# Float32r products that read their moving operand, and write their bank, from the last column to the first

## The chip, the cores and the metric

One core of one Trainium2 chip. The metric is the device time of one execution in microseconds; the time given is the median of three runs. Below, PE (or TensorE) is the engine of the matrix products, PEld its weight loads, DVE VectorE, ACT ScalarE, POOL GpSimd, SP the queue that issues the loads.

## The reference

Three transformer-like blocks over 512 tokens of width 1024, in float32. The first has a bidirectional mLSTM, a 2-D neighbourhood attention and a cross attention to 256 memory tokens, whose outputs are gated and merged, and a feed-forward part with a depthwise convolution. The second has a short convolution and the third an attention with forgetting, each with a feed-forward part of width 2816. Nearly all of the arithmetic is in linear layers such as

```python
def conv_glu_ffn(h, w_up, w_conv, b_conv, w_down):
    a, u = jnp.split(h @ w_up, 2, axis=-1)
    return (jax.nn.gelu(dwconv3(a, w_conv, b_conv)) * u) @ w_down
```

with `w_up` of 1024 x 5632 and `w_down` of 2816 x 1024.

## The kernel before

Activations lie with the features on the 128 partitions and the tokens along the row: a block of 128 features is one tile of 128 x 512. A linear layer is cut into units. A unit makes 128 output features for all 512 tokens: it takes 128 x 1024 weights (the down layers 7 or 8 blocks at a time, the branch layers 4) and sums over the blocks in one PSUM bank.

Products run in float32r, a float32 type with a shortened mantissa that TensorE takes in one pass. To keep float32's accuracy each operand is held as a high and a low part, both float32r: XH and XL, MH and ML (memory), YH and YL (branches), GH and GL (merged), FH and FL (feed-forward), AH and AL (in AHL) for activations, WH and WL for weights. A block k of a unit is three products, all with the weights stationary (128 x 128) and the activations moving (128 x 512, for the memory 128 x 256): WH·XH, WH·XL, WL·XH. In `unit` these are L1652, L1653 and L1654; a unit of 8 blocks is 24 products into one bank. The last of them adds to the semaphore `unit_done`. The two banks LB alternate from unit to unit, and `lin_free` says that the reader of a bank is done.

The same three products stand in `part` of `linear` (L1889 to L1891, for the first two units of some layers), in the start of the kernel (L1828, L1831, L1837, an order written out by hand; L1849, L1850, L1853), in `bout` (L2049 to L2051) and `bout_ends` (L2062, L2063, L2066), and two of them in `gate_unit` (L1770, L1771) and `forget_unit` (L1949, L1950, with 48 stationary columns). Other products are float32r too but are not of this kind: `value_blocks` (L1965 to L1967) holds the activations stationary and moves the weights; `norm` (L1671, L1672) and `f_sums` (L2036, L2038) have constant stationary operands. Attention runs in plain float32: its scores (L1790, L1786, L1802, L1992), transposes (L1741, L2004, L1729) and products with the values (L1706, L1761, L2018). One plain float32 product is two passes, each with its own row in the profile.

Weights come from HBM through SP into a ring RAW of four units; ACT copies a unit to WH (L655), POOL makes WL = RAW - WH in four pieces of 256 columns (L519), and TensorE waits for `lo_ready`. DVE reads the banks when a unit is full: residual sums (L1399) and the feed-forward's two halves (L1429, L1434). All waits of TensorE ahead of a unit are for whole tiles of 512 columns: a block of the activations, a unit of the weights, a free bank.

Of the kernel before, what the change touches and what calls it, by code (L numbers as in the profile page):

```python
# [18 lines left out]
P = 128  # L19
D = 1024  # L20
KB = D // P
# [6 lines left out]
NSLOT = 4  # L28
# [160 lines left out]
def two_blocks(nc, A, out):  # L189
# [1444 lines left out]
    def _(pe):  # L1634
        mm = nc.tensor.matmul

        def unit(u0, j, i, per, kc, xh, xl, k0, dst, start=True, stop=True, width=S, ready=None, halfway=None):


            s = (u0 + j) % NSLOT  # L1640
            pe.wait_ge(lo_ready, i * per + (u0 + j + 1))
            for k in range(kc):
                if halfway and k == kc // 2:
                    halfway()
                if ready:
                    pe.wait_ge(ready[0], ready[1] + k + 1)
                w = slice(k * P, (k + 1) * P)
                if isinstance(xh, list):
                    a, b = xh[k0 + k][:, 0:width], xl[k0 + k][:, 0:width]
                else:  # L1650
                    a, b = xh[:, k0 + k, 0:width], xl[:, k0 + k, 0:width]
                mm(dst[:, 0:width], WH[:, s, w], a, start=start and k == 0, stop=False)  # L1652
                mm(dst[:, 0:width], WH[:, s, w], b, start=False, stop=False)  # L1653
                last = mm(dst[:, 0:width], WL[:, s, w], a, start=False, stop=stop and k == kc - 1)  # L1654
            last.then_inc(unit_done, 1)

        def norm(name, src, width, total):
# [107 lines left out]
        def gate_unit(u, dst):  # L1765

            pe.wait_ge(lo_ready, u + 1)
            for k in range(KB):
                w = slice(k * P, (k + 1) * P)
                mm(dst[:], WH[:, u % NSLOT, w], XH[:, k, :], start=k == 0, stop=False)  # L1770
                last = mm(dst[:], WH[:, u % NSLOT, w], XL[:, k, :], start=False, stop=k == KB - 1)  # L1771
            last.then_inc(unit_done, 1)

        for t, (un, st) in enumerate(SLOTS):
# [37 lines left out]
            if un:  # L1812
                o = LEV[un]
                if un not in (("nav", 0), ("xq", 0)):
                    pe.wait_ge(lin_free, o + 1)
                if un == ("memk", 0):
                    norm("mem", TD[:, 0:M], M, SPL["mem"] + KB)
                if t == 0:
                    for n, (tt, part, ks) in enumerate(START_ORDER):
                        bb = mixer_bank(LEV[SLOTS[tt][0]])  # L1820
                        if part == "h":
                            pe.wait_ge(hi_ready, tt + 1)
                        for k in ks:
                            w = slice(k * P, (k + 1) * P)
                            ends = n == START_LAST[tt] and k == KB - 1
                            if part == "h":
                                pe.wait_ge(xh_ready, k + 1)
                                last = mm(bb[:], WH[:, tt, w], XH[:, k, :], start=k == 0, stop=False)  # L1828
                            elif part == "l":
                                pe.wait_ge(split_ready, k + 1)  # L1830
                                last = mm(bb[:], WH[:, tt, w], XL[:, k, :], start=False, stop=ends)  # L1831
                            else:
                                if tt < 2 and k < KB - 2:
                                    pe.wait_ge(first_lo[tt], k // 2 + 1)
                                else:
                                    pe.wait_ge(lo_ready, tt + 1)
                                last = mm(bb[:], WL[:, tt, w], XH[:, k, :], start=False, stop=ends)  # L1837
                        if n == START_LAST[tt]:
                            last.then_inc(unit_done, 1)
                        if (tt, part) == (2, "l"):  # L1840
                            norm("x", SS[:], S, SPL["x"] + KB)
                elif t < 3:
                    pass
                elif t < 5:
                    b = mixer_bank(o)
                    pe.wait_ge(hi_ready, t + 1)
                    for k in range(KB):
                        w = slice(k * P, (k + 1) * P)
                        mm(b[:], WH[:, t % NSLOT, w], XH[:, k, :], start=k == 0, stop=False)  # L1849
                        mm(b[:], WH[:, t % NSLOT, w], XL[:, k, :], start=False, stop=False)  # L1850
                    pe.wait_ge(lo_ready, t + 1)
                    for k in range(KB):
                        last = mm(b[:], WL[:, t % NSLOT, k * P:(k + 1) * P], XH[:, k, :], start=False, stop=k == KB - 1)  # L1853
                    last.then_inc(unit_done, 1)
                elif un[0] in ("memk", "memv"):
                    unit(0, UIDX[un], 0, 0, KB, MH, ML, 0, LB[o % 2], width=M)
                elif un[0] == "gate":
                    gate_unit(UIDX[un], LB[o % 2])
                else:
                    unit(0, UIDX[un], 0, 0, KB, XH, XL, 0, mixer_bank(o))  # L1860
# [14 lines left out]
        def linear(name, iters, per, xh, xl, ready, norm_of=None, halfway=None, two=0):  # L1875


            def part(j, k0, k1):

                s = (U[name] + j) % NSLOT  # L1880
                bank_ = LB[(O[name] + j) % 2]
                if k0 == 0:
                    pe.wait_ge(lin_free, O[name] + j + 1)
                    pe.wait_ge(lo_ready, U[name] + j + 1)
                for k in range(k0, k1):
                    pe.wait_ge(ready[0], ready[1] + k + 1)
                    w = slice(k * P, (k + 1) * P)
                    a, b = (xh[k][:], xl[k][:]) if isinstance(xh, list) else (xh[:, k, :], xl[:, k, :])
                    mm(bank_[:], WH[:, s, w], a, start=k == 0, stop=False)  # L1889
                    mm(bank_[:], WH[:, s, w], b, start=False, stop=False)  # L1890
                    last = mm(bank_[:], WL[:, s, w], a, start=False, stop=k == KB - 1)  # L1891
                if k1 == KB:
                    last.then_inc(unit_done, 1)

            def two_units():

                part(0, 0, KB - 1)
                part(1, 0, two)
                part(0, KB - 1, KB)
                if norm_of:  # L1900
                    norm(norm_of, SS[:], S, SPL[norm_of] + KB)
                part(1, two, KB)

            def body(i, first):
                if first and two:
                    two_units()
                for j in range(2 if first and two else 0, per):
                    pe.wait_ge(lin_free, i * per + (O[name] + j + 1))
                    if first and j == 0:
                        unit(U[name], j, i, per, KB, xh, xl, 0, LB[O[name] % 2], ready=ready,  # L1910
                             halfway=halfway)
                        if norm_of:
                            norm(norm_of, SS[:], S, SPL[norm_of] + KB)
                    else:
                        unit(U[name], j, i, per, KB, xh, xl, 0, LB[(O[name] + j) % 2])

            body(0, True)
            with pe.Fori(1, iters) as i:
                body(i, False)
# [21 lines left out]
        def forget_unit():  # L1941
# [4 lines left out]
            for k in range(KB):  # L1946
                pe.wait_ge(ready, have + k + 1)
                w = slice(k * P, k * P + 48)
                mm(LB[O["f"] % 2][0:48, :], WH[:, s, w], XH[:, k, :], start=k == 0, stop=False)  # L1949
                last = mm(LB[O["f"] % 2][0:48, :], WH[:, s, w], XL[:, k, :], start=False, stop=k == KB - 1)  # L1950
            last.then_inc(unit_done, 1)

        def value_blocks(h, u, blocks):
# [86 lines left out]
        def bout(n, k0, k1):  # L2040
# [4 lines left out]
            for k in range(k0, k1):  # L2045
                if n == 0 or k == FA_LAST - 1:
                    pe.wait_ge(ol_ready, k + 1)
                w = slice(k * P, (k + 1) * P)
                mm(BOUT[n][:], WH[:, slot, w], AH[:, k, :], start=k == 0, stop=False)  # L2049
                mm(BOUT[n][:], WH[:, slot, w], AL[:, k, :], start=False, stop=False)  # L2050
                last = mm(BOUT[n][:], WL[:, slot, w], AH[:, k, :], start=False, stop=k == KB - 1)  # L2051
            if k1 == KB:
                last.then_inc(unit_done, 1)
            elif k1 == KB - 1 and n < NSLOT:
# [2 lines left out]
        def bout_ends():  # L2057
# [1 line left out]
            k = KB - 1  # L2059
            pe.wait_ge(oh_ready, KB)  # L2060
            for n in range(NSLOT):
                mm(BOUT[n][:], WEH[:, n, :], AH[:, k, :], start=False, stop=False)  # L2062
                mm(BOUT[n][:], WEL[:, n, :], AH[:, k, :], start=False, stop=False)  # L2063
            pe.wait_ge(ol_ready, KB)
            for n in range(NSLOT):
                mm(BOUT[n][:], WEH[:, n, :], AL[:, k, :], start=False, stop=True).then_inc(unit_done, 1)  # L2066

        for t in range(TB):
            last = mm(bank[6][:, 2 * t:2 * t + 2], SS[:, t * P:(t + 1) * P], ONES[:, 0:2], start=True, stop=True)
# [149 lines left out]
```

## Time and profile before

| | |
|---|---|
| median of 3 runs | 2099.25 us (2098.92 to 2099.32) |
| span of the profiled execution | 2098.1 us, 1.15 us under the median |
| instructions in the profile | 29633 |
| TensorE busy | 2090.3 us, 9860 matmuls |
| granted clock of TensorE, mean | 1.000 |
| POOL, DVE, ACT busy | 1164.5, 972.7, 884.3 us |
| mean rate of the DMA queues | 97 GB/s |

The profile is one execution taken by the hardware profiler; its span runs from the first to the last instruction, and the time of a run is slightly longer. Matmuls overlap: the row of one shows a duration that reaches from its start to its modelled end, and the next starts before that end. So the rate of TensorE is read from the distance between starts in the timeline, and the busy time counts overlapping rows once.

### The profile page before, as it was taken

The page shows a single profiled execution, that of the slowest core. Times are in us where ns is not written, and L with a number is a line of the kernel's source. Part 1 is how long each engine was busy: PE and PEld are TensorE (multiplying, and loading weights), DVE is VectorE, ACT ScalarE, POOL GpSimd, SP SyncE. Part 2 cuts the span into 40 slices and gives each one's busy share as a digit, 9 for nine tenths or more (in the row PEclk, how much of TensorE's full clock was granted, in tenths as well). Part 3 has the DMA queues.
Part 4 walks back from the last instruction along what each step waited for, and adds up shares of the span by engine and source line. Part 5 has one row for each costly group of instructions (what it writes and reads, how often), then busy time and mean ns, then how long its engine had stood idle before and what let it go on. Part 6 is the DMA issues. An engine that isn't in the chain of part 4 may idle for free.

```text
span 2098.1 us, 29633 instructions
## 1 busy us (share of the span) xinstructions
PE 2090.3 (100%) x9860; PEld 1709.4 (81%) x9860; DVE 972.7 (46%) x1682; ACT 884.3 (42%) x1355; POOL 1164.5 (56%) x1554
## 2 busy tenths in 40 slices
PE   9999999999999999999999999999999999999999
PEld 7788888888888888888888888888777778888887
DVE  6567564334455551234445544213377755545300
ACT  5544556223434343332244344224466655434321
POOL 8553346556555556555455656565544536556653
PEclk9999999999999999999999999999999999999999
DMA  6333222323332333323233333333322213333332
GB/s 234 119 99 114 63 64 70 106 78 123 92 100 93 96 94 102 95 91 100 91 101 100 96 94 89 108 94 101 111 81 81 81 61 101 100 100 90 103 92 76
DMA packets 62667, 203.70 MB, mean 97 GB/s; under 512 B 7056, under 2 KB 8720, under 8 KB 62576
## 3 DMA queue, kind: packets, MB, share of 16 engines
q1 hardware_dynamic: 60624, 201.54, 30.9%
q10 hardware_dynamic: 1952, 0.99, 0.2%
q8 instruction: 52, 0.85, 0.2%
q14 instruction: 39, 0.32, 0.0%
HBM read 199.42 MB, written 2.26 MB: 96 GB/s over the span
## 4 chain that ended last, share of the span: by engine, by line
PE 98%; DVE 1%; DMA 0%; DVEq 0%; ACT 0%; issue 0%; ACTq 0%; SPq 0%
PE bank L1652 28%; PE bank L1654 28%; PE bank L1653 28%; PE bank L1992 1%; PE bank L2018 1%; PE bank L1761 1%; PE bank L2004 1%; PE bank L1706 1%; PE bank L1965 1%; PE bank L1967 1%; PE bank L1966 1%; PE bank L1891 1%; PE bank L1889 1%; PE bank L1890 1%; PE bank L2049 1%; PE bank L1802 1%
## 5 line engine op out<-in xcount | busy, mean ns | idle before, releaser
L519 POOL TENSOR_TENSOR WL<-RAW,WH 128x256 fp32r<-128x256 f32 x1424 | 1105.8, 809 | 865.7 <-ACT WH L655 858.8
L1652 PE MATMUL bank<-XH,WH 128*128 128x512 f32 x1688 | 661.2, 392 | 0.3 <-DVE FG L1571 0.3
L1654 PE MATMUL bank<-XH,WL 128*128 128x512 f32 x1688 | 657.2, 389 | 0.0
L1653 PE MATMUL bank<-XL,WH 128*128 128x512 f32 x1688 | 656.9, 389 | 0.0
L655 ACT ACTIVATE WH<-RAW 128x1024 fp32r<-128x1024 f32 (+1 forms) x366 | 372.9, 1023 | 236.1 <-PE bank L1654 208.4
L1652 PEld LDWEIGHTS bank<-XH,WH 128*128 128x128 f32 x1688 | 316.9, 188 | 68.4 <-issue 2.8
L1654 PEld LDWEIGHTS bank<-XH,WL 128*128 128x128 f32 x1688 | 316.9, 188 | 66.7
L1653 PEld LDWEIGHTS bank<-XL,WH 128*128 128x128 f32 x1688 | 317.0, 188 | 64.5
L1652 PE MATMUL bank<-FH,WH 128*128 128x512 f32 x528 | 205.4, 389 | 0.0
L1653 PE MATMUL bank<-FL,WH 128*128 128x512 f32 x528 | 205.4, 389 | 0.0
L1654 PE MATMUL bank<-FH,WL 128*128 128x512 f32 x528 | 205.4, 389 | 0.0
L1399 DVE TENSOR_TENSOR X<-X,bank 128x512 f32 (+1 forms) x48 | 32.9, 685 | 292.4 <-PE bank L1654 283.9
L882 ACT ACTIVATE TD<-TC 128x512 f32<-128x512 f32 x66 | 41.7, 632 | 278.0 <-DVE TC L1143 188.0
L1143 DVE SCALAR_TENSOR_TENSOR TC<-TA,PAR,TC 128x511 f32<-128x511 f32 (+1 forms) x134 | 108.9, 813 | 22.4 <-issue 21.8
L1653 PEld LDWEIGHTS bank<-FL,WH 128*128 128x128 f32 x528 | 99.1, 188 | 20.7
L1654 PEld LDWEIGHTS bank<-FH,WL 128*128 128x128 f32 x528 | 99.1, 188 | 20.7
L1652 PEld LDWEIGHTS bank<-FH,WH 128*128 128x128 f32 x528 | 99.1, 188 | 20.4
L1429 DVE TENSOR_TENSOR TA<-bank,R 128x512 f32<-128x512 f32 x66 | 45.6, 691 | 124.1 <-PE bank L1654 116.1
L1434 DVE TENSOR_TENSOR TE<-bank,R 128x512 f32<-128x512 f32 x66 | 45.6, 691 | 110.0 <-PE bank L1654 110.0
L885 ACT ACTIVATE FH<-TA 128x512 f32 x66 | 41.8, 633 | 126.3 <-DVE TA L1438 126.3
L1440 DVE TENSOR_TENSOR FL<-TA,FH 128x512 f32 x66 | 60.1, 911 | 61.7 <-ACT FH L885 61.7
L849 ACT ACTIVATE XH<-X,PAR (+1 forms) x40 | 29.0, 724 | 134.9 <-DVE X L1399 134.9
(336 smaller groups left out, 2618.5 us busy)
## 6 DMA issues: line engine op xcount, KB each, us to landing
RAW<-in_w_up SPq DMA_DIRECT2D x132, 512.0 KB, 3.5
RAW<-in_w_att SPq DMA_DIRECT2D x50, 512.0 KB, 3.6
RAW<-in_w_down SPq DMA_DIRECT2D x48, 448.0 KB, 3.2
RAW<-in_w_down SPq DMA_DIRECT2D x24, 512.0 KB, 3.5
RAW<-in_w_ain SPq DMA_DIRECT2D x24, 512.0 KB, 3.4
RAW<-in_w_fa SPq DMA_DIRECT2D x24, 512.0 KB, 3.6
RAW<-in_w_mrg SPq DMA_DIRECT2D x15, 512.0 KB, 3.9
RAW<-in_w_mrg SPq DMA_DIRECT2D x24, 256.0 KB, 2.7
```

Source lines behind the costliest of these rows:

```text
L519: last = nc.gpsimd.tensor_tensor(WL[:, s, w], RAW[:, s, w], WH[:, s, w].bitcast(F32), ALU.subtract)
L655: A_(WH[:, s, w], RAW[:, s, w], ACT.Copy).then_inc(hi_ready, 1)
L882: A_(TD[:], TC[:], fn).then_inc(glu_ready, 1)
L885: A_(blk(FH, i * 2 + n), TA[:], ACT.Copy).then_inc(ffh_ready, 1)
L1143: last = v.scalar_tensor_tensor(out=TC[:, -d:S], in0=c[:, 0:S + d], scalar=w[k], in1=TC[:, -d:S], op0=ALU.mult, op1=ALU.add)
L1399: v.tensor_tensor(blk(X, nn), blk(X, nn), b[:], ALU.add).then_inc(lin_free, 1)
L1429: v.tensor_tensor(TA[:], LB[0 if (O[name] % 2) == 0 else 1][:], R[:], ALU.mult)\
L1434: v.tensor_tensor(TE[:], LB[1 if (O[name] % 2) == 0 else 0][:], R[:], ALU.mult)\
L1440: v.tensor_tensor(blk(FL, nn), TA[:], blk(FH, nn).bitcast(F32), ALU.subtract).then_inc(ffl_ready, 1)
L1652: mm(dst[:, 0:width], WH[:, s, w], a, start=start and k == 0, stop=False)
L1653: mm(dst[:, 0:width], WH[:, s, w], b, start=False, stop=False)
L1654: last = mm(dst[:, 0:width], WL[:, s, w], a, start=False, stop=stop and k == kc - 1)
```

## The change

A helper `lin` takes the place of `mm` in all products named above that have stationary weights. It gives the same operands, with the moving one and the output both in descending order of columns, so that column c of the operand still goes to column c of the bank. `value_blocks`, `norm`, `f_sums` and the plain float32 products keep `mm`.

```diff
+        def lin(dst, w, x, start, stop):
+
+            return mm(dst[:, ::-1], w, x[:, ::-1], start=start, stop=stop)
+
...
-                mm(dst[:, 0:width], WH[:, s, w], a, start=start and k == 0, stop=False)
-                mm(dst[:, 0:width], WH[:, s, w], b, start=False, stop=False)
-                last = mm(dst[:, 0:width], WL[:, s, w], a, start=False, stop=stop and k == kc - 1)
+                lin(dst[:, 0:width], WH[:, s, w], a, start=start and k == 0, stop=False)
+                lin(dst[:, 0:width], WH[:, s, w], b, start=False, stop=False)
+                last = lin(dst[:, 0:width], WL[:, s, w], a, start=False, stop=stop and k == kc - 1)
...
-                    mm(bank_[:], WH[:, s, w], a, start=k == 0, stop=False)
-                    mm(bank_[:], WH[:, s, w], b, start=False, stop=False)
-                    last = mm(bank_[:], WL[:, s, w], a, start=False, stop=k == KB - 1)
+                    lin(bank_[:], WH[:, s, w], a, start=k == 0, stop=False)
+                    lin(bank_[:], WH[:, s, w], b, start=False, stop=False)
+                    last = lin(bank_[:], WL[:, s, w], a, start=False, stop=k == KB - 1)
...
```

The rest of the diff is the same replacement of `mm` by `lin` at L1770 and L1771, L1828, L1831 and L1837, L1849, L1850 and L1853, L1949 and L1950, L2049 to L2051, and L2062, L2063 and L2066.

## Rows read from the trace of the kernel before

**Rows 1.** Head of the page: span, then busy time of each engine.

```profile
span 2098.1 us, 29633 instructions
PE 2090.3 (100%) x9860; PEld 1709.4 (81%) x9860; DVE 972.7 (46%) x1682; ACT 884.3 (42%) x1355; POOL 1164.5 (56%) x1554
```

**Rows 2.** Span and mean granted clock of TensorE.

```profile
core 0: 2098.1 us, clock 1.000
```

**Rows 3.** Chain of work that ended last: by engine, by line.

```profile
PE 98%; DVE 1%; DMA 0%; DVEq 0%; ACT 0%; issue 0%; ACTq 0%; SPq 0%
PE bank L1652 28%; PE bank L1654 28%; PE bank L1653 28%; PE bank L1992 1%; PE bank L2018 1%; PE bank L1761 1%; PE bank L2004 1%; PE bank L1706 1%; PE bank L1965 1%; PE bank L1967 1%; PE bank L1966 1%; PE bank L1891 1%; PE bank L1889 1%; PE bank L1890 1%; PE bank L2049 1%; PE bank L1802 1%
```

**Rows 4.** Busy time by stretch (start:end, length, engines, clock, DMA).

```profile
400.00:1400.00 1000.00, 999.56 (x4404) 826.08 (x4403) 416.00 (x543) 365.34 (x429) 578.99 (x753) 1.00 0.32 97
...
sum 2098.00, PE 2090.33 PEld 1709.37 DVE 972.73 ACT 884.31 POOL 1164.49; mean PE 522.58 PEld 427.34 DVE 243.18 ACT 221.08 POOL 291.12
```

**Rows 5.** Timeline near 1000 us: start, us, engine, line, shapes.

```profile
999.83 0.39 PE L1654 MATMUL bank<-XH,WL 128*128 128x512 f32 x1
999.83 0.19 PEld L1652 LDWEIGHTS bank<-XH,WH 128*128 128x128 f32 x1
1000.06 0.39 PE L1652 MATMUL bank<-XH,WH 128*128 128x512 f32 x1
...
1003.91 0.39 PE L1654 MATMUL bank<-XH,WL 128*128 128x512 f32 x1
```

**Rows 6.** Timeline of 256-column products, first and last of 21.

```profile
88.10 0.28 PE L1652 MATMUL bank<-MH,WH 128*128 128x256 f32 x1
...
90.50 0.28 PE L1654 MATMUL bank<-MH,WL 128*128 128x256 f32 x1
```

**Rows 7.** Whole span, matmuls and loads of L1652 alone, then of L1889.

```profile
0.00:2098.10 2098.10, 1012.11 (x2600) 488.29 (x2600) 1.00 0.31 97
0.00:2098.10 2098.10, 25.32 (x64) 12.02 (x64) 1.00 0.31 97
```

**Rows 8.** Groups by line and shape: the other edited places, first line of each.

```profile
L2049 PE MATMUL bank<-AHL,WH 128*128 128x512 f32 x60 | 24.1, 402 | 0.0
...
L1828 PE MATMUL bank<-XH,WH 128*128 128x512 f32 x24 | 7.5, 401 | 0.9 <-ACT XH L685 0.9
...
L1849 PE MATMUL bank<-XH,WH 128*128 128x512 f32 x16 | 6.4, 398 | 0.0
...
L1770 PE MATMUL bank<-XH,WH 128*128 128x512 f32 x8 | 3.2, 406 | 0.0
L1949 PE MATMUL bank<-XH,WH 128*48 128x512 f32 x8 | 3.2, 399 | 0.0
...
L2062 PE MATMUL bank<-AHL,WEH 128*128 128x512 f32 x4 | 1.7, 420 | 0.0
```

**Rows 9.** Groups of the page: busy us, mean ns of one, idle before.

```profile
L1653 PE MATMUL bank<-XL,WH 128*128 128x512 f32 x1688 | 656.9, 389 | 0.0
...
L1652 PEld LDWEIGHTS bank<-XH,WH 128*128 128x128 f32 x1688 | 316.9, 188 | 68.4 <-issue 2.8
```

**Rows 10.** Timeline of the mLSTM scores: one plain float32 product, two passes.

```profile
230.32 1.02 PE L1802 MATMUL bank<-Q,K 128*128 128x512 f32 x2
```

**Rows 11.** Line L1802: durations min/median/max in ns, first and last start.

```profile
L1802 PE MATMUL bank<-Q,K x32: 590/591/667, 214.2 to 329.7; 128*128 128x512 f32 x32
```

**Rows 12.** Timeline of the forget unit, first and last of 16 products.

```profile
1440.38 0.40 PE L1949 MATMUL bank<-XH,WH 128*48 128x512 f32 x1
...
1443.91 0.40 PE L1950 MATMUL bank<-XL,WH 128*48 128x512 f32 x1
```

**Rows 13.** POOL's group of the low weights.

```profile
L519 POOL TENSOR_TENSOR WL<-RAW,WH 128x256 fp32r<-128x256 f32 x1424 | 1105.8, 809 | 865.7 <-ACT WH L655 858.8
```

**Rows 14.** What TensorE waited for, longest of its rows: us, times, longest.

```profile
PE bank L1676 <- DVE KN L1073: 1.3, 1, 1.3
```

More of the change, by code:

```diff
@@ L1769, in gate_unit @@
                 w = slice(k * P, (k + 1) * P)
-                mm(dst[:], WH[:, u % NSLOT, w], XH[:, k, :], start=k == 0, stop=False)
-                last = mm(dst[:], WH[:, u % NSLOT, w], XL[:, k, :], start=False, stop=k == KB - 1)
+                lin(dst[:], WH[:, u % NSLOT, w], XH[:, k, :], start=k == 0, stop=False)
+                last = lin(dst[:], WH[:, u % NSLOT, w], XL[:, k, :], start=False, stop=k == KB - 1)
             last.then_inc(unit_done, 1)
@@ L1827, in _ @@
                                 pe.wait_ge(xh_ready, k + 1)
-                                last = mm(bb[:], WH[:, tt, w], XH[:, k, :], start=k == 0, stop=False)
+                                last = lin(bb[:], WH[:, tt, w], XH[:, k, :], start=k == 0, stop=False)
                             elif part == "l":
                                 pe.wait_ge(split_ready, k + 1)
-                                last = mm(bb[:], WH[:, tt, w], XL[:, k, :], start=False, stop=ends)
+                                last = lin(bb[:], WH[:, tt, w], XL[:, k, :], start=False, stop=ends)
                             else:
@@ L1836, in _ @@
                                     pe.wait_ge(lo_ready, tt + 1)
-                                last = mm(bb[:], WL[:, tt, w], XH[:, k, :], start=False, stop=ends)
+                                last = lin(bb[:], WL[:, tt, w], XH[:, k, :], start=False, stop=ends)
                         if n == START_LAST[tt]:
@@ L1848, in _ @@
                         w = slice(k * P, (k + 1) * P)
-                        mm(b[:], WH[:, t % NSLOT, w], XH[:, k, :], start=k == 0, stop=False)
-                        mm(b[:], WH[:, t % NSLOT, w], XL[:, k, :], start=False, stop=False)
+                        lin(b[:], WH[:, t % NSLOT, w], XH[:, k, :], start=k == 0, stop=False)
+                        lin(b[:], WH[:, t % NSLOT, w], XL[:, k, :], start=False, stop=False)
                     pe.wait_ge(lo_ready, t + 1)
                     for k in range(KB):
-                        last = mm(b[:], WL[:, t % NSLOT, k * P:(k + 1) * P], XH[:, k, :], start=False, stop=k == KB - 1)
+                        last = lin(b[:], WL[:, t % NSLOT, k * P:(k + 1) * P], XH[:, k, :], start=False, stop=k == KB - 1)
                     last.then_inc(unit_done, 1)
@@ L1948, in forget_unit @@
                 w = slice(k * P, k * P + 48)
-                mm(LB[O["f"] % 2][0:48, :], WH[:, s, w], XH[:, k, :], start=k == 0, stop=False)
-                last = mm(LB[O["f"] % 2][0:48, :], WH[:, s, w], XL[:, k, :], start=False, stop=k == KB - 1)
+                lin(LB[O["f"] % 2][0:48, :], WH[:, s, w], XH[:, k, :], start=k == 0, stop=False)
+                last = lin(LB[O["f"] % 2][0:48, :], WH[:, s, w], XL[:, k, :], start=False, stop=k == KB - 1)
             last.then_inc(unit_done, 1)
@@ L2048, in bout @@
                 w = slice(k * P, (k + 1) * P)
-                mm(BOUT[n][:], WH[:, slot, w], AH[:, k, :], start=k == 0, stop=False)
-                mm(BOUT[n][:], WH[:, slot, w], AL[:, k, :], start=False, stop=False)
-                last = mm(BOUT[n][:], WL[:, slot, w], AH[:, k, :], start=False, stop=k == KB - 1)
+                lin(BOUT[n][:], WH[:, slot, w], AH[:, k, :], start=k == 0, stop=False)
+                lin(BOUT[n][:], WH[:, slot, w], AL[:, k, :], start=False, stop=False)
+                last = lin(BOUT[n][:], WL[:, slot, w], AH[:, k, :], start=False, stop=k == KB - 1)
             if k1 == KB:
@@ L2061, in bout_ends @@
             for n in range(NSLOT):
-                mm(BOUT[n][:], WEH[:, n, :], AH[:, k, :], start=False, stop=False)
-                mm(BOUT[n][:], WEL[:, n, :], AH[:, k, :], start=False, stop=False)
+                lin(BOUT[n][:], WEH[:, n, :], AH[:, k, :], start=False, stop=False)
+                lin(BOUT[n][:], WEL[:, n, :], AH[:, k, :], start=False, stop=False)
             pe.wait_ge(ol_ready, KB)
             for n in range(NSLOT):
-                mm(BOUT[n][:], WEH[:, n, :], AL[:, k, :], start=False, stop=True).then_inc(unit_done, 1)
+                lin(BOUT[n][:], WEH[:, n, :], AL[:, k, :], start=False, stop=True).then_inc(unit_done, 1)
         for t in range(TB):
```

## The prediction

> **What bounds the kernel now.** I read the head of the page first: TensorE is busy 2090.3 of 2098.1 us, and no other engine is above 56% [rows 1]. The granted clock is 1.000 over the span, that is its upper level, 2.4 GHz, so no time is to be had from the clock [rows 2]. The chain of waits is TensorE for 98%, and 3 x 28 = 84% of the span lies on the three lines of `unit` [rows 3]. So this is a kernel in which one engine issues products one behind the other, and its time is the number of products times the distance from one start to the next. Stage by stage it is the same: in the long middle stage TensorE has 999.56 of 1000 us, while DVE, ACT and POOL have 416, 365 and 579 [rows 4].
>
> The number to read is therefore the distance between starts, not the duration of one matmul. A product of 512 columns is shown with 0.39 us, but the next one starts long before its end. From 999.83 to 1003.91 us lie 18 distances: 4.08 / 18 = 226.7 ns [rows 5]. Products of 256 columns follow each other from 88.10 to 90.50 us in 20 distances, 120.0 ns each [rows 6]. The difference, 106.7 ns for 256 columns, is 0.417 ns a column, which is one column per cycle at the granted level. What is left over is the same for both widths: 226.7 - 512 x 0.417 = **13.3 ns that each product costs beyond its columns**. That is 6% of the distance, and the columns themselves are already at the array's rate. Only these two parts can change: the rate per column and the fixed part.
>
> **The change, part by part.** It removes no instruction, adds none and moves none. Each product of the named kind keeps its weights, its operand tile and its bank; its moving pattern starts at the last column and steps down, and so does its output. How many are these? L1652 issues 2600, and L1653 and L1654 follow it one for one: 7800 [rows 7]. `linear`'s parts have 64 x 3, `bout` 60 x 3 [rows 7, 8], the start 24 x 3 and 16 x 3, the gate unit 8 x 2, the forget unit 8 x 2, the last piece of `bout` 4 x 3 [rows 8]. Together 7800 + 192 + 180 + 72 + 48 + 16 + 16 + 12 = **8336** products; 192 of them (64 x 3, the memory units) have 256 columns, and 8144 have 512. At 226.7 and 120.0 ns they take 1846 + 23 = 1869 us, 89% of the span. One nanosecond on each is 8.3 us. About 0.2% of the time, 4 us, is what a measurement of this kernel can tell from no change: half a nanosecond per product.
>
> The weight loads are not edited. Each starts with the product before it [rows 5] and takes 188 ns [rows 9], inside the 226.7. The semaphores stay with the same instructions: a product waits for its whole block of 512 columns, and the readers of a bank wait for the last product of the unit and then read it all, so it doesn't matter to them in which order its columns came. Banks alternate between units, and the order inside a bank meets no other engine. These parts cost nothing, and what covers them is the semaphore at the unit's end, which the change leaves where it is. Queues of SP, POOL, ACT and DVE are passed by nothing.
>
> So the sum has one unknown, the distance between two descending products. No product in this trace reads downward, so I bound it from the nearest rows. From below: the columns alone, 213.4 ns, with the fixed part gone; 8336 x 13.3 = 111 us less, 1987 us of span. From above: plain float32 passes, which on this engine take twice as long per column: two of them of 512 columns take 1.02 us from the first start to the last end [rows 10] and one lasts 591 ns [rows 11], so the distance is 1.02 - 0.59 = 0.43 us. That is 202 ns more, by the more exact durations, 591 - 389 ns [rows 9, 11]. For 8144 products 1645 us, for the 192 narrow ones half of that each, 19 us: 3762 us of span. Between ends that far apart I take the row that is nearest: the same float32r product with the same tiles, of which only the order of addresses differs, 226.7 ns. Two neighbouring columns are still neighbours in memory, in the same tile and bank; nothing in the fixed part is seen to depend on where a product's addresses start: with XH and XL behind each other the distance stays the same, and the fixed part is one at both widths [rows 5, 6]. **The sum is 2098.1 + 0 = 2098.1 us** against the profiled execution's own span; the median of the runs, 2099.25, lies 1.15 us above it, so I forecast 2099.
>
> **The rivals.** *Half rate (slower).* Descending addresses may lose whatever lets this engine read or write two 4-byte elements for every one that the plain float32 pass takes. Place: every one of the 8336 products; price: 202 ns each, 3763 us; it decides as soon as the pair of columns is formed by position in memory rather than in the stream. For it speaks that a 4-byte operand does run at half rate in one mode here [rows 10]; against it, that this mode also computes something else, so its rate need not be the port's. The Trainium skill (PSUM — Partial Sum Buffer, Specifications) says that any non-contiguous access pattern slows matmuls significantly, the bank being organised in 8-byte lines; whether a step of minus one counts as such it does not say, and no run here shows it. By that rule, taken literally, the time would be this rival's; taken by lines, a descending run still fills every line with two columns in a row and the forecast stands. Chance 0.16.
>
> *A larger fixed part (slower).* The rate holds, but a descending pattern takes longer to start. The nearest row of a product with a larger fixed part is the forget unit's, with 48 stationary columns: from 1440.38 to 1443.91 us lie 15 distances of 235 ns [rows 12], 8.6 ns above the usual. On 8336 products that is 72 us: 2171 us. Chance 0.14, most of it below that price.
>
> *A smaller fixed part (faster).* The columns are already at the array's rate, so the 13.3 ns may lie in how one operand's read or one bank's write hands over to the next; the order of addresses could touch this. If all of it went, 111 us: 1988; if half, 2044. For it: it is a cost that every float32r product pays, and nothing else on the chain stands behind it. Against it: consecutive products already go to unrelated addresses (XH, XL, XH), and the distance doesn't move. What would be late next: POOL needs 4 pieces of 809 ns, 3.2 us, for the low weights of a unit [rows 13], whose 24 products would take 24 x 213.4 = 5.1 us instead of 5.4, and the longest wait of TensorE is now 1.3 us and for DVE [rows 14], so the gain would stay. The Trainium skill (TensorE: Matmul & The Clock Gate, "Wait — 56ns, not 53.3ns?") gives about 2.5 ns of fixed cost per matmul of another type; this trace has 13.3, so the trace disagrees for float32r. By that figure the faster end would be 8336 x 10.8 = 90 us less. Chance 0.28.
>
> *The change doesn't do what it says:* reversing both sides could be undone on the way to the instruction, and the product would be the old one. That gives the forecast's time and is in its chance.
>
> **How the numbers follow.** No change 0.42, with a range of its own of 2095 to 2103 us; faster 0.28; slower 0.30 (0.16 + 0.14). The likeliest is no change, 2099 us. The range takes the lower bound of the unknown, 1988, and on the other side the fixed part of the 48-column row, rounded down to 2165, since most of that rival lies below its price; half rate, 0.16, is left out, with a little of the larger fixed part.
>
> **What would show it.** In the changed profile I look at the same stretch near 1000 us: 18 distances in 4.08 us is the forecast; 7.7 us would be half rate; 3.84 us the fixed part gone. The mean of L1652 and L1653 should stay near 390 ns, its share of the chain at 28%, weight loads at 188 ns, plain float32 passes and the products with stationary activations (L1965 to L1967, not edited) where they were. A distance that moved only on the edited lines and not on L1965 to L1967 would prove the direction at work. The prediction is wrong if it moves by over half a nanosecond; it is wrong in its reasoning if the time moves while the distance does not.

## The result and the profile after

The changed kernel takes 2149.95 us (2149.72 to 2150.16), the kernel before 2099.28 us beside it: a ratio of 1.0241, 95% interval 1.0227 to 1.0256. It is slower by 50.7 us, where no change was forecast; the time lies inside the stated range.

The head of the changed kernel's page, then the first entries of its chain by line:

```profile
span 2148.4 us, 29633 instructions
PE 2141.7 (100%) x9860; PEld 1712.4 (80%) x9860; DVE 974.7 (45%) x1682; ACT 883.6 (41%) x1355; POOL 1148.8 (53%) x1554
...
PE 99%; DVE 0%; ACT 0%; issue 0%; ACTq 0%; DVEq 0%
PE bank L1639 90%; PE bank L1996 1%; PE bank L2022 1%; PE bank L1765 1%; PE bank L2008 1%; PE bank L1710 1%; PE bank L1969 1%; PE bank L1970 1%; PE bank L1971 1%; PE bank L1806 1%; PE bank L1745 0%; PE bank L1794 0%; PE bank L1790 0%; PE bank L1680 0%; PE bank L1733 0%; PE bank L2042 0%
```

All edited products now have the helper's line, L1639; unedited lines have moved by four. Against [rows 1, 3] what is new is TensorE's busy time, 51.4 us longer. The number of instructions is the same, no wait has been added, and the other engines have the same instructions to run (POOL is busy 15.7 us less, but the chain is TensorE for 99%). The timeline near 1000 us shows where the time is, first and 21st start:

```profile
999.62 0.40 PE L1639 MATMUL bank<-XH,WL 128*128 128x512 f32 x1
...
1004.29 0.40 PE L1639 MATMUL bank<-XL,WH 128*128 128x512 f32 x1
```

20 distances in 4.67 us are 233.5 ns, against 226.7 in [rows 5]. The two traces have their 9860 matmuls in the same order, so distances can be set against each other one by one: of the edited products of 512 columns, 8050 have a distance of at most 245 ns in both traces, and its mean went from 226.98 to 233.35 ns, 6.37 ns each, 51 us. The rest are the places where another kind of product follows. Not all widths moved. Products of 256 columns, first and last of 15, and the forget unit, first and last of 16:

```profile
89.42 0.28 PE L1639 MATMUL bank<-MH,WH 128*128 128x256 f32 x1
...
91.08 0.28 PE L1639 MATMUL bank<-MH,WL 128*128 128x256 f32 x1
...
1475.99 0.40 PE L1639 MATMUL bank<-XH,WH 128*48 128x512 f32 x1
...
1479.49 0.40 PE L1639 MATMUL bank<-XL,WH 128*48 128x512 f32 x1
```

1.66 / 14 = 118.6 ns where it was 120.0 [rows 6], and 3.50 / 15 = 233.3 where it was 235 [rows 12]. So the cost is neither one per product nor one per column, and the product that was long before didn't get longer. The groups by line and shape show the unedited ones where they were; the first line is of the kernel before, the rest of the changed one:

```profile
L1965 PE MATMUL bank<-WH,XH 128*128 128x512 f32 x64 | 25.0, 391 | 0.0
```

```profile
L1639 PE MATMUL bank<-XL,WH 128*128 128x512 f32 x1768 | 699.8, 397 | 0.0
...
L1969 PE MATMUL bank<-WH,XH 128*128 128x512 f32 x64 | 25.0, 391 | 0.0
...
L1806 PE MATMUL bank<-Q,K 128*128 128x512 f32 x32 | 16.3, 592 | 0.0
```

The edited product has 397 ns instead of 389 [rows 9]; L1969, the products with stationary activations, has the 391 ns it had as L1965, and the plain float32 pass 592 ns, 591 before [rows 11]. The starts of the products with stationary activations are 227.5 ns apart before and 227.6 after. So the sign that the prediction named came: the distance moved on the edited lines alone.

### The profile page after: what moved, and what is told of

It is laid out like the page before. It is cut to its first block, busy times and chain, and to the rows that moved or that the text cites. A ratio compares the mean times of both kernels' runs of the same rounds, so it can differ in the third digit from the quotient of the medians.

```text
span 2148.4 us, 29633 instructions
## 1 busy us (share of the span) xinstructions
PE 2141.7 (100%) x9860; PEld 1712.4 (80%) x9860; DVE 974.7 (45%) x1682; ACT 883.6 (41%) x1355; POOL 1148.8 (53%) x1554
## 4 chain that ended last, share of the span: by engine, by line
PE 99%; DVE 0%; ACT 0%; issue 0%; ACTq 0%; DVEq 0%
PE bank L1639 90%; PE bank L1996 1%; PE bank L2022 1%; PE bank L1765 1%; PE bank L2008 1%; PE bank L1710 1%; PE bank L1969 1%; PE bank L1970 1%; PE bank L1971 1%; PE bank L1806 1%; PE bank L1745 0%; PE bank L1794 0%; PE bank L1790 0%; PE bank L1680 0%; PE bank L1733 0%; PE bank L2042 0%
## 5 line engine op out<-in xcount | busy, mean ns | idle before, releaser
L519 POOL TENSOR_TENSOR WL<-RAW,WH 128x256 fp32r<-128x256 f32 x1424 | 1090.3, 797 | 929.4 <-ACT WH L655 924.2
L1639 PE MATMUL bank<-XH,WH 128*128 128x512 f32 x1776 | 708.5, 400 | 0.3 <-DVE FG L1571 0.3
L1639 PE MATMUL bank<-XL,WH 128*128 128x512 f32 x1776 | 703.0, 397 | 0.0
L1639 PE MATMUL bank<-XH,WL 128*128 128x512 f32 x1760 | 694.8, 398 | 0.0
L1639 PEld LDWEIGHTS bank<-XH,WH 128*128 128x128 f32 x1776 | 333.4, 188 | 84.5 <-issue 3.9
L1639 PEld LDWEIGHTS bank<-XL,WH 128*128 128x128 f32 x1776 | 333.5, 188 | 79.2 <-issue 0.2
L1639 PEld LDWEIGHTS bank<-XH,WL 128*128 128x128 f32 x1760 | 330.9, 188 | 80.3 <-issue 0.5
L1639 PE MATMUL bank<-FL,WH 128*128 128x512 f32 x528 | 209.8, 397 | 0.0
L1639 PE MATMUL bank<-FH,WL 128*128 128x512 f32 x528 | 209.8, 397 | 0.0
L1639 PE MATMUL bank<-FH,WH 128*128 128x512 f32 x528 | 209.8, 397 | 0.0
L1639 PE MATMUL bank<-AHL,WH 128*128 128x512 f32 x504 | 161.3, 402 | 0.5 <-DVE FQ L1512 0.3
L1639 PEld LDWEIGHTS bank<-AHL,WH 128*128 128x128 f32 x504 | 92.9, 188 | 32.7 <-issue 9.6
L1639 PEld LDWEIGHTS bank<-FH,WL 128*128 128x128 f32 x528 | 99.3, 188 | 24.0
L1639 PEld LDWEIGHTS bank<-FH,WH 128*128 128x128 f32 x528 | 99.3, 188 | 23.9
L1639 PEld LDWEIGHTS bank<-FL,WH 128*128 128x128 f32 x528 | 99.3, 188 | 23.9
```

The costliest lines, as they stand in the source:

```text
L519: last = nc.gpsimd.tensor_tensor(WL[:, s, w], RAW[:, s, w], WH[:, s, w].bitcast(F32), ALU.subtract)
L1639: return mm(dst[:, ::-1], w, x[:, ::-1], start=start, stop=stop)
```

## The experiments

**Which side costs: trains of products.** This kernel leaves out the whole computation; each line of code issues 49 products behind each other.

```diff
+        for n in range(N): last = mm(B[0][:], w(n), x(n), start=n == 0, stop=n == N - 1)
+        for n in range(N): last = mm(B[1][:, ::-1], w(n), x(n)[:, ::-1], start=n == 0, stop=n == N - 1)
+        for n in range(N): last = mm(B[2][:], w(n), x(n)[:, ::-1], start=n == 0, stop=n == N - 1)
+        for n in range(N): last = mm(B[3][:, ::-1], w(n), x(n), start=n == 0, stop=n == N - 1)
...
```

> A kernel that leaves out the whole computation and only measures: trains of 49 products each, one line of code per train, that differ in the direction of the moving read and of the bank's write, in width, in stationary columns, in the address of the weights and in type. The distance is read from each line's busy time, (busy - one duration) / 48. Theory R (the read): a descending moving read costs 6.6 ns per product of 512 columns, so the trains 'descending read only' and 'both' stand at 233 ns and 'descending write only' at 227 ns. Theory W (the write): 'write only' at 233, 'read only' at 227. Theory M (the mismatch with the weight load): the cost hangs on how the addresses of the weights and of the moving operand run against each other, so that shifting the weights by 2 to 64 columns, or giving all products the same weights or the same moving tile, moves the distance by several ns in the descending trains; R and W expect no move. A rival on width: the cost is one per product (R and W: descending 128, 256 and 384 columns are 6.6 ns longer too), against the 256-column products of the changed kernel, whose mean distance is not longer than before.

The busy time of one line in the whole span, in this order: ascending, both sides descending, read only, write only, directions in turn. (A row has the stretch and its length, the busy time of PE and of PEld with the number of instructions, the granted clock, the DMA share and GB/s.)

```profile
0.00:700.90 700.90, 11.27 (x49) 9.20 (x49) 1.00 0.03 9
0.00:700.90 700.90, 11.60 (x49) 9.21 (x49) 1.00 0.03 9
0.00:700.90 700.90, 11.60 (x49) 9.21 (x49) 1.00 0.03 9
0.00:700.90 700.90, 11.29 (x49) 9.20 (x49) 1.00 0.03 9
0.00:700.90 700.90, 11.45 (x49) 9.21 (x49) 1.00 0.03 9
```

Less one duration and over 48: 226.7, 233.4, 233.4, 227 and 230 ns. (Below, a train's distance is the mean distance between its starts from the ninth product on.) The read carries it all, the write nothing, as theory R had it. Two other answers were not foreseen. Theories R and W had the same cost at each width; instead, descending adds nothing at 128 and 320 columns (111.7 and 146.7 either way), takes 1.7 ns off at 256 (120.0 to 118.3) and adds 4.4 at 384. And the ascending train moved when the weights' columns were taken from another place: 230.7 ns with the weights 2 columns further on, 233.4 with 4, 233.3 with 8 and 16, 226.7 again with 64; the descending train stayed at 233.3 for all of these. Giving all products the same weights or the same moving tile changed nothing in either direction. Plain float32 (429.2) and bfloat16 (215.8) had the same distance in both directions. Theory M had expected the weights' place to count in the descending trains; there it did not, but it does where the read ascends.

**The read alone and the write alone, in the kernel.** Kernel before, with one side reversed in the up and down layers and DVE reading those banks backwards:

```diff
+        def one(dst, w, x, start, stop):
+            return mm(dst, w, x[:, ::-1], start=start, stop=stop)
...
-                    v.tensor_tensor(TA[:], LB[0 if (O[name] % 2) == 0 else 1][:], R[:], ALU.mult)\
+                    v.tensor_tensor(TA[:], LB[0 if (O[name] % 2) == 0 else 1][:, ::-1], R[:], ALU.mult)\
```

> The kernel before, with the up and down layers alone (44 x 24 + 24 x 22 = 1584 products each time, three times: 4752) reading their moving operand from the last column and writing the bank in ascending order, so that the bank holds the tokens backwards and DVE reads it backwards. Theory R (the descending read costs 6.6 ns): 2099 + 4752 x 0.0066 = 2130 us. Theory W (the descending write costs it): 2099 us. Both needed: 2099 us.

> The same 4752 products read in ascending order and write their bank from the last column; DVE reads the bank backwards as in the run before. Theory R: 2099 us. Theory W: 2130 us. Both needed: 2099 us. If both runs stood at 2130, DVE's backward read or either side alone would carry it.

Measured: 2130.85 us for the read (ratio 1.0150, 1.0120 to 1.0179), 2099.20 us for the write (0.9999, 0.9988 to 1.0010). Groups of the first and then of the second kernel:

```profile
L1638 PE MATMUL bank<-FH,WH 128*128 128x512 f32 x528 | 209.8, 397 | 0.0
...
L1434 DVE TENSOR_TENSOR TE<-bank,R 128x512 f32<-128x512 f32 x66 | 45.6, 691 | 125.7 <-PE bank L1638 125.7
```

```profile
L1638 PE MATMUL bank<-FH,WH 128*128 128x512 f32 x528 | 205.4, 389 | 0.0
...
L1434 DVE TENSOR_TENSOR TE<-bank,R 128x512 f32<-128x512 f32 x66 | 45.6, 691 | 108.9 <-PE bank L1638 108.9
```

Theory R holds to within 1 us, in the kernel too; DVE reads a bank backwards in the 691 ns that it had forwards in the kernel before, and only waits longer for TensorE where that is slower.

**Places.** More trains: the start of the moving operand shifted by m columns and that of the weights by w, and the order turned inside blocks or by whole blocks. The tiles of these trains start a multiple of 256 bytes apart, and the places are counted from their starts.

```diff
+        for n in range(N): last = mm(B[4][:], WH[:, n % 4, n // 4 % 7 * P + 16:n // 4 % 7 * P + 16 + 128], XW[:, n // 3 % 4, 0:0 + 512], start=n == 0, stop=n == N - 1)
...
+        for n in range(N): last = mm(B[3][:], w(n), x(n).rearrange('p (a b) -> p a b', b=64)[:, :, ::-1], start=n == 0, stop=n == N - 1)
+        for n in range(N): last = mm(B[4][:], w(n), x(n).rearrange('p (a b) -> p a b', b=64)[:, ::-1, :], start=n == 0, stop=n == N - 1)
```

> Trains of 49 products alone again, the rest of the computation left out. In the first trains the weights' place mattered in ascending trains (at 0 or 64 columns 226.7 ns, at 4 to 16 columns 233.4) and not in descending ones (233.3 everywhere). Theory C (the two reads, of moving operand and of weights, meet in SBUF, and their relative place decides): shifting moving operand and weights by the same 16, 32 or 48 columns gives 226.7 again when ascending, and some pair of places gives 226.7 when descending. Theory A (each read has its own alignment of 64 columns, independent of the other): with weights at 0, ascending stays 226.7 for a moving operand at any place, or is 233 at every place that is not a multiple of 64, and the place of the weights adds its own; descending stays 233.3 at all 16 pairs. Theory B (blocks): if the order of whole blocks costs, reversing blocks of 4 to 128 columns with ascending columns inside costs as much as full reversal from some block size down; if the order inside a block costs, reversing inside blocks of some size costs 6.6 ns. Swapped pairs and swapped halves cost nothing before, so both are expected to begin between 2 and 256 columns.

Busy time of one line, ascending: m 0 and w 0; m 0, w 16; m 16, w 16; m 16, w 32; m 48, w 48; then descending inside blocks of 64, and blocks of 64 in descending order:

```profile
0.00:874.30 874.30, 11.29 (x49) 9.20 (x49) 1.00 0.02 8
0.00:874.30 874.30, 11.61 (x49) 9.22 (x49) 1.00 0.02 8
0.00:874.30 874.30, 11.29 (x49) 9.20 (x49) 1.00 0.02 8
0.00:874.30 874.30, 11.61 (x49) 9.22 (x49) 1.00 0.02 8
0.00:874.30 874.30, 11.29 (x49) 9.20 (x49) 1.00 0.02 8
0.00:874.30 874.30, 11.60 (x49) 9.22 (x49) 1.00 0.02 8
0.00:874.30 874.30, 11.29 (x49) 9.20 (x49) 1.00 0.02 8
```

All 16 pairs, by the difference of the two places (each row stands for four pairs):

| m - w, in columns, modulo 64 | ascending, ns | descending, ns |
|---|---|---|
| 0 | 226.7 | 233.3 |
| 16 | 228.8 to 228.9 | 233.3 |
| 32 | 232.2 to 232.4 | 233.3, once 236.7 |
| 48 | 233.3 | 233.3 |

In ascending trains with places that are multiples of 16 columns only the difference counts, as theory C says: shifting both by the same amount restores 226.7. Its other half, that a descending read would find a place of its own with 226.7, did not come true. Theory B: turning the order of blocks costs nothing for blocks of 64 and 128, turning the columns inside them costs the full 6.6 ns; inside blocks of 4 it costs nothing, inside blocks of 16 even 40 ns. What counts is thus the order within 64 columns, 256 bytes, but not within 4 columns, 16 bytes. The difference modulo 64 columns is not the whole rule, though. Ascending again, the weights 127 columns late and the moving operand 1 column late have the same difference, 1; the third row is a tile put at a fixed address, 150 KiB, read in ascending order:

```profile
0.00:874.30 874.30, 11.59 (x49) 9.20 (x49) 1.00 0.02 8
0.00:874.30 874.30, 11.76 (x49) 9.20 (x49) 1.00 0.02 8
0.00:874.30 874.30, 11.59 (x49) 9.20 (x49) 1.00 0.02 8
```

These are 233.3, 236.7 and 233.3 ns. In the same way the weights 4 columns late gave 233.4 ns in the first trains, and a moving operand 60 columns late, the same difference, 226.7 in the scan below. The tile at the fixed address had 240.0 ns when read in descending order, which none of the 16 pairs has; its place relative to the weights is not on record. What else counts stays open. A finer scan and two kernels followed.

> Trains of 37 products alone, the rest of the computation left out: the moving operand at each of 64 places (0 to 63 columns past a multiple of 256 bytes), ascending and descending, with the weights at a multiple of 256 bytes. Theory C (two reads that meet, a period of 64 columns): ascending moves between about 226.7 ns (places 0 and 63) and 237, with no jump of rate; descending between 233 and 240. Open, and to be told by this run: whether any place, in either direction, lies below 226.7 ns. If one does, the kernel before isn't at the best place.

Busy time of one train of 37, ascending at places 0, 5 and 7, descending at 0 and 31:

```profile
0.00:1161.70 1161.70, 8.55 (x37) 6.94 (x37) 1.00 0.02 6
0.00:1161.70 1161.70, 9.04 (x37) 7.13 (x37) 1.00 0.02 6
0.00:1161.70 1161.70, 8.55 (x37) 6.92 (x37) 1.00 0.02 6
0.00:1161.70 1161.70, 8.80 (x37) 6.95 (x37) 1.00 0.02 6
0.00:1161.70 1161.70, 9.12 (x37) 7.02 (x37) 1.00 0.02 6
```

Ascending goes from 226.6 or 226.7 (places 0, 7, 15, 39, 59, 60 and 63) to 240.1, descending from 233.3 to 242.3, a little past what was expected at the top. No place in either direction lies below the one that the kernel before has.

**Only the weights' place.** The kernel before, all products ascending; two small tiles of 32 bytes move in front of the weights:

```diff
-    MX = fixed("MX", [P, 4])
-    NX = fixed("NX", [P, 4])
...
+    MX = fixed("MX", [P, 4])
+    NX = fixed("NX", [P, 4])
     WH = fixed("WH", [P, NSLOT, UW], F32R)
...
-    zone = (top[0] + line - 1) // line * line
+    zone = (top[0] + 255) // 256 * 256
```

> The kernel before with ascending products; only the weights' tiles WH and WL start 64 bytes later (two small tiles are moved in front of them), while all moving operands stay on multiples of 256 bytes. Theory C, from the train with the weights 16 columns late: 233.3 instead of 226.7 ns, 8144 x 6.6 = 54 us more, and some 2 ns on each of the 192 products of the values: 2150 to 2154 us, the time of the changed kernel without any descending read. Rival D (the direction itself costs, in the address generator): 2099 us.

2149.46 us (ratio 1.0238, 1.0221 to 1.0255), the time of the changed kernel, without one descending address. Its head and two starts, 20 distances apart:

```profile
span 2148.4 us, 29633 instructions
...
999.70 0.40 PE L1652 MATMUL bank<-XH,WH 128*128 128x512 f32 x1
...
1004.36 0.40 PE L1654 MATMUL bank<-XH,WL 128*128 128x512 f32 x1
```

4.66 / 20 = 233.0 ns. The products of the values, which move the weights, went from 227.5 to 229.5 ns, the 2 ns that were expected. Rival D had 2099 us here and misses: a place alone can cost as much as the change did. Whether a downward step costs something too is for the next run.

**Descending by blocks.** The changed kernel with

```diff
-            return mm(dst[:, ::-1], w, x[:, ::-1], start=start, stop=stop)
+            turn = lambda t: t.rearrange("p (a b) -> p a b", b=64)[:, ::-1, :]
+            return mm(turn(dst), w, turn(x), start=start, stop=stop)
```

> The changed kernel with the order of blocks of 64 columns descending and the columns inside each block ascending, on both sides. Theory C (place within 256 bytes decides): back to 226.7 ns, 2099 us. Rival D (descending steps cost, or a pattern with a negative step costs at its start): 2150 us, or something in between if each descending step costs its share.

2099.30 us (ratio 1.0000, 0.9990 to 1.0010). Seven jumps downward in a product of 512 columns, from block to block, cost nothing. In the train that turns 4 columns at a time three steps of four go down, and it had 226.7 ns as well. So it is not the step downward as such that costs, but the order within 256 bytes.

**Is the 13.3 ns of [rows 5, 6] the same thing?** Trains in which one read is held at one column, or is half as wide:

```diff
+        for n in range(N): last = mm(B[1][:], w(n), XW[:, n // 3 % 4, 0:0 + 1].to_broadcast([P, S]), start=n == 0, stop=n == N - 1)
...
```

> Trains of 49 products alone, the rest of the computation left out: the moving read or the weights' read held at one column (step zero), so that it stays at one place in SBUF, or cut to 64 partitions, or both operands in bfloat16. Open is whether the 13.3 ns that the ascending product has beyond its columns are also two reads that meet. Theory C1 (all of it is meeting): with a read held in one place the distance falls toward the 215.8 ns of the bfloat16 train, or rises by more than 20 ns where the held place is the one the other needs; and in bfloat16, whose reads are half as many bytes, no place moves the distance from 215.8. Theory C2 (13.3 ns belong to the float32r product, only the part above them is meeting): no held or narrowed train lies below 226.7 ns.

Busy time of one line: ascending; the same column 512 times; the same 16 columns 32 times; bfloat16 at place 0 and at place 32:

```profile
0.00:282.60 282.60, 11.27 (x49) 9.20 (x49) 1.00 0.06 23
0.00:282.60 282.60, 10.83 (x49) 9.32 (x49) 1.00 0.06 23
0.00:282.60 282.60, 12.02 (x49) 9.30 (x49) 1.00 0.06 23
0.00:282.60 282.60, 10.75 (x49) 4.71 (x49) 1.00 0.06 23
0.00:282.60 282.60, 10.74 (x49) 4.80 (x49) 1.00 0.06 23
```

226.7, 217.8, 241.9, 215.8 and 215.8 ns. With the moving read held still, 8.9 of the 13.3 ns are gone, at all three places tried; bfloat16 does not move with the place at all. C2 falls: most of what I had called the fixed part of a float32r product belongs to the walk of the moving read through its columns. That two reads meet there, as C1 says, is not shown: holding the weights' read instead gave 231 to 232 ns, no gain, and 233.3 when the moving read descends. On 64 partitions the ascending train kept its 226.7 ns.

**An order that meets less?** Held pieces of 4 columns also gave 217.8, so orders were tried that stay at one place modulo 256 bytes for longer.

```diff
+        def o(t, g, c):
+            return t.rearrange("p (a g c) -> p g a c", g=g, c=c)
...
+        for n in range(N): last = mm(o(B[1][:], 16, 4), w(n), o(XW[:, n // 3 % 4, 0:0 + 512], 16, 4), start=n == 0, stop=n == N - 1)
...
```

> Trains of 49 products alone, the rest of the computation left out. The columns are taken in another order: c columns from each block of g x c columns, then the next c of each block ('g16 c4' takes 4 columns of every block of 64, then the next 4), so that the moving read stays at one place within 256 bytes for longer; with the bank written in the same order or in its own. Theory C: 'g16 c4' comes near the train with 4 columns held (217.8 ns) and lies below the 226.7 of the natural order, at most places; orders with a period of 128 bytes lie between or are as long as before. Rival (the order costs address steps, or the bank does not take 4-column pieces at rate): 227 to 240 ns or more, above all where the bank is written in that order too.

Busy time of one line: natural order; g16 c4 on both sides; g4 c4 on both sides; natural read with the bank written in the order g16 c4:

```profile
0.00:683.30 683.30, 11.27 (x49) 9.20 (x49) 1.00 0.03 10
0.00:683.30 683.30, 13.79 (x49) 9.43 (x49) 1.00 0.03 10
0.00:683.30 683.30, 11.25 (x49) 9.20 (x49) 1.00 0.03 10
0.00:683.30 683.30, 11.28 (x49) 9.21 (x49) 1.00 0.03 10
```

A miss: g16 c4 is the worst of the orders in pieces of 4 (277.8 ns), so it seems that different pieces of 16 bytes at the same place modulo 256 bytes are slow when read one after the other; pieces of 2 columns go at less than half rate (487 ns). Of 17 orders that differ from the natural one, one, g4 c4, lies under it, 226.2 ns. The order of the write is free again.

**That order in the kernel.**

```diff
-            return mm(dst[:, ::-1], w, x[:, ::-1], start=start, stop=stop)
+            turn = lambda t: t.rearrange("p (a g c) -> p g a c", g=4, c=4)
+            return mm(turn(dst), w, turn(x), start=start, stop=stop)
```

> The changed kernel with the one order that lay below the natural one in the trains: 4 columns from each 16, then the next 4 of each 16, on both sides ('g4 c4', 226.2 ns in the train against 226.7). Theory C: the trains' distances carry over, 8144 x 0.5 = 4 us less than before, about 2095 us. Rival (the order's distance swings between 220 and 239 ns from product to product, and its mean hangs on the addresses of each tile, so it doesn't carry over): 2099 us or more.

2088.51 us (2084.42 to 2089.21), ratio 0.9944, 0.9931 to 0.9958: faster than the kernel before by 11 us and than the changed one by 61. Theory C had promised 4 us, from the trains; its rival had no gain. Busy time of L1639 in the changed kernel, and of L1640 in the kernel with blocks of 64 (which has the time of the kernel before) and in this one:

```profile
0.00:2148.40 2148.40, 1946.56 (x8336) 1547.62 (x8336) 1.00 0.31 95
```

```profile
0.00:2097.70 2097.70, 1895.18 (x8336) 1545.55 (x8336) 1.00 0.32 97
```

```profile
0.00:2084.70 2084.70, 1881.31 (x8336) 1542.43 (x8336) 1.00 0.32 98
```

(1881.3 - 1895.2) / 8336 is 1.7 ns less per product, where the train had 0.5; the change as it was made is 51.4 us more, 6.2 ns per product. In this kernel distances between neighbours swing from 218 to 239 ns, and the spread of its five runs, 5 us, is wider than that of any other here. Why it gains more than in the train stays open.

## Why the prediction was wrong

- **What bounds the kernel** held: no wait of more than 0.9 us came or went, the time moved with the distance between starts and with nothing else.
- **The count of 8336 products** held exactly, and with it the scale of 8.3 us per nanosecond: 50.7 / 8.336 is 6.1 ns, and the distances show 6.4 on the products of 512 columns and -1.4 on those of 256.
- **The step that failed** is the value taken between the bounds: "nothing in the fixed part is seen to depend on where a product's addresses start". The value taken was the 226.7 ns of ascending products; the descending ones measured 233.35, and e_read_only shows that the read alone does it. The trace could not show it, because XH and XL lie a multiple of 256 bytes apart, as the weights do: in all of the kernel's ordinary products the two reads have one and the same relative place, and the scan shows that it is one of the best in 64. (Nor is the rest the same at each width: the ascending trains of 448, 480 and 496 columns have 16.0 to 16.7 ns beyond their columns.) A quantity that never varies in a trace tells nothing about what it depends on. The 226.7 ns were a favourable alignment, not a property of the product.
- **The weight load** was put at nothing because its 188 ns lie inside the distance [rows 9]. That was wrong of its read where the moving read ascends: moving the weights alone took such trains from 226.7 to as much as 234.3 ns, and the kernel from 2099.28 to 2149.46 us. It overlaps in time, and its place still counts.
- **The row that was misread**, [rows 12], had 235 ns for 48 stationary columns. I used it as the price of a larger fixed part; descending, this very product got shorter, to 233.3. Trains of 32 to 96 stationary columns, at the same places as the full ones, have 230 to 233.4 ns in ascending order and 233.3 in descending order: what makes the narrower product long when ascending is not shown, and it is no measure of what a descending pattern costs. The upper end of the range came from this row, so it is luck that the range holds the result.
- **The rivals.** The larger fixed part, at 0.14, is what happened, with 6.4 instead of 8.6 ns per product, and by another mechanism than "a descending pattern takes longer to start": it is not paid at the start, as the widths show. Half rate did not occur: descending steps of one column have the full rate per column, and plain float32, bfloat16 and the bank's write were not touched by the direction. With this falls the literal reading of the sentence cited from the Trainium skill (PSUM — Partial Sum Buffer, Specifications): a bank written downward, or in pieces of 4 columns 256 bytes apart, took the same 226.7 ns.
- **The smaller fixed part** was right that there is something to be had in the 13.3 ns: held still, the read gives back 8.9 of them. But reversing goes the wrong way. The Trainium skill (TensorE: Matmul & The Clock Gate, "Wait — 56ns, not 53.3ns?") has 2.5 ns beyond the columns; the bfloat16 train agrees (215.8 - 213.4 = 2.4), the float32r ones only come near it with the moving read held.

Left open: what inside the memory repeats every 256 bytes is not seen in any view, nor why a descending read has no place as good as the best ascending one. That the weights' read takes part is shown for the ascending read alone, by the weights' place, which moves the distance in trains and moved the kernel by 50 us. For the descending read, the change itself, it is not shown: those trains stayed at 233.3 ns, 236.7 once, wherever the weights lay. A product without a weight load was not tried.

## What to carry to other kernels

When TensorE is the bound with float32r products, compare the distance between starts with columns over clock: what is left over (13 ns of 227 here) can hang on where the moving operand and the weights lie relative to each other modulo 256 bytes, so it is worth keeping both on multiples of 256 bytes, the best of the places tried here, and testing a shift before anything else. Direction and order of the moving read count as its place does; the order of the bank's write did not. And a price that is constant all over a trace is not thereby a constant: ask what has been the same all the time.

## What was not expected of the hardware

- An engine that hardly waits in the profile lost 2.4% to an address: 64 bytes more in front of the weights, 2149.46 instead of 2099.28 us, while its longest wait stayed at 1.3 us.
- In ascending trains the same 37 products take 226.6 to 240.1 ns each by place alone. Many of the steady distances lie near 226.7, 233.3 and 240.0, steps of 6.7 ns, the time of 16 columns.
- Reading 16 columns again and again is slower (241.9 ns) than reading 512 different ones (226.7), and reading 1 or 4 again and again is faster (217.8).
